# A decode-and-prompt trunk on eight cores: the sample's convolution state is stored and its pooling state loaded between the halves of the last convolution group

### Which function is being tuned?

```python
def pool_mixer(p, buf, start_pos, w_pg, pool_scale):
    pp = jnp.concatenate([buf, p], axis=1)                          # (Bt, L+15, W_B)
    cs = jnp.cumsum(pp.astype(jnp.float32), axis=1)
    ...
    return out, pp[:, -POOL_BUF:]

def short_conv(xc, bg, cg, buf, conv_w):
    L = xc.shape[1]
    cx = cg * xc
    cp = jnp.concatenate([buf, cx], axis=1)                         # (Bt, L+2, W_C)
    y = conv_w[0] * cp[:, 0:L] + conv_w[1] * cp[:, 1:L + 1] + conv_w[2] * cp[:, 2:L + 2]
    return bg * y, cp[:, -CONV_BUF:]

def trunk_layer(x, pool_buf, conv_buf, ...):
    h = rmsnorm(x, pre_g)
    proj = jnp.einsum('bld,de->ble', h, w_in)                       # (Bt, L, IN_TOTAL)
    u, v, z_a, p, z_b, xc, bg, cg, z_c = jnp.split(proj, IN_SPLITS, axis=-1)
    a_out, vn = chunk_gmlp(u, v, v_g, w_s, b_s)
    b_out, new_pool = pool_mixer(p, pool_buf, start_pos, w_pg, pool_scale)
    c_out, new_conv = short_conv(xc, bg, cg, conv_buf, conv_w)
    mix = jnp.concatenate([a_out * silu(z_a), b_out * silu(z_b), c_out * silu(z_c)], axis=-1)
    return x + rmsnorm(einsum(mix, w_out), post_g), new_pool, new_conv, vn
```

### What was edited?

In each layer the store of the sample's convolution state and the load of its pooling state into the same tile are issued between the first and the second half of the last convolution group, not behind the whole stage. The small store of the prompt's state (`nsc_p`) stays where it was and so comes after them.

```diff
@@ c_stage
                 c_pairs(l, c, 0, pa, pb, [], [lambda: prep(0)], vn_t)
+                if c == 5:
+                    sp_dma(nsc_s[l], samp[:, 0:6 * SB * 10], [R["samp"]], [], d_out)
+                    sp_dma(samp, sp_in[l], [], [R["samp"]] + R_sx, d_c["samp"])
                 c_pairs(l, c, 1, pa, pb, [lambda: prep(1)], [], vn_t)
@@ layer loop
             c_stage(l, pr)
             sp_dma(nsc_p[l], stc[:].rearrange("p a b -> p (a b)"), [R["stc"]], [], d_out)
-            sp_dma(nsc_s[l], samp[:, 0:6 * SB * 10], [R["samp"]], [], d_out)
-            sp_dma(samp, sp_in[l], [], [R["samp"]] + R_sx, d_c["samp"])
             job = b_stage(l)
```

### What did one profiled run look like?

How to read it: one execution, slowest core, us unless ns; L and a number is a source line. 1 busy time by engine, 2 the same in 40 slices (tenths; PEclk the granted TensorE clock), 3 DMA queues, 4 the chain that set the end, 5 groups by cost and what they waited for, 6 DMA issues and landing times.

```text
span 1899.0 us, 33476 instructions; the slowest of 8 cores (1872.1 to 1899.0 us)
## 1 busy us (share of the span) xinstructions
PE 1824.1 (96%) x9842; PEld 904.3 (48%) x10040; DVE 1538.0 (81%) x2416; ACT 902.6 (48%) x1746; POOL 392.7 (21%) x698
## 2 busy tenths in 40 slices
PE   6899999999899999989999999999999999999998
PEld 3445444444455444444455544444445554444443
DVE  4788898778778888877878888877787888887776
ACT  4445565335444566534444556543444445663332
POOL 4601000114350000201444000020246100002011
PEclk9999999999999999999999999999999999999999
DMA  9723332728942222463884232253586222227144
GB/s 230 139 34 56 45 45 39 134 80 208 208 109 44 54 36 45 66 117 114 196 216 81 40 59 45 40 102 92 147 212 168 43 50 39 37 45 138 65 163 166
DMA packets 132037, 187.43 MB, mean 99 GB/s; under 512 B 71442, under 2 KB 77202, under 8 KB 131860
## 3 DMA queue, kind: packets, MB, share of 16 engines
q0 software_dynamic: 41040, 71.39, 25.2%
q1 hardware_dynamic: 90820, 113.89, 20.7%
HBM read 198.79 MB, written 42.35 MB: 127 GB/s over the span
## 4 chain that ended last, share of the span: by engine, by line
PE 81%; DMA 6%; DVE 5%; issue 4%; ACT 2%; POOL 1%; SPq 0%; DVEq 0%; ACTq 0%; POOLq 0%; another core or an unknown queue 0%
PE ps L657 42%; PE ps L1161 14%; PE ps L456 13%; PE ps L529 8%; DMA sb_samp<-sp_in 2%; DVE sb_ar L435 2%; PE ps L1173 1%; PE ps L748 1%; DVE sb_ar L431 1%; DMA nsc_s<-sb_samp 1%; ACT sb_ar L427 1%; DMA x_mid<-sb_ar 1%; POOL sb_stats L449 1%; DMA sb_mix<-w_v 1%; PE ps L1057 1%
## 5 line engine op out<-in xcount | busy, mean ns | idle before, releaser
L427 ACT ACTIVATE sb_ar<-ps 128x512 f32<-128x512 f32 (+3 forms) x774 | 488.3, 639 | 590.8 <-PE ps L657 353.1
L456 PE MATMUL ps<-sb_hT,sb_ring 128*128 128x128 bf16 (+1 forms) x2408 | 339.6, 289 | 21.0 <-ACT sb_samp L427 16.1
L657 PE MATMUL ps<-sb_wout,sb_ring 128*128 128x512 bf16 x1115 | 290.1, 379 | 2.0
L657 PE MATMUL ps<-sb_hT,sb_ring 128*128 128x512 bf16 x1116 | 289.7, 379 | 1.7
L456 PEld LDWEIGHTS ps<-sb_hT,sb_ring 128*128 128x128 bf16 x2432 | 193.4, 99 | 179.1 <-issue 29.7
L431 DVE TENSOR_TENSOR sb_ar<-sb_ar 128x512 f32<-128x512 f32 (+5 forms) x332 | 256.5, 773 | 23.0 <-DVE sb_ar L431 13.1
L393 POOL DMA_DIRECT2D sb_ring<-w_t x176 | 96.3, 547 | 865.1 <-PE ps L657 385.5
L529 PE MATMUL ps<-sb_mix,sb_hT 128*128 128x512 bf16 (+1 forms) x1064 | 182.8, 331 | 13.6 <-DVE sb_mix L562 5.2
L1161 PE MATMUL ps<-sb_wout,sb_mix 128*128 128x512 bf16 x755 | 176.8, 379 | 5.0 <-DVE ps L1111 4.3
L449 POOL TENSOR_TENSOR sb_stats<-sb_stats,sb_neghalf 128x1 f32<-128x1 f32 x204 | 172.4, 845 | 30.6 <-POOL sb_stats L447 1.0
L657 PE MATMUL ps<-sb_wout,sb_tex 128*128 128x512 bf16 x650 | 170.9, 380 | 3.5 <-DVE sb_tex L642 2.1
(11 more groups left out here) (117 smaller groups left out, 2187.2 us busy)
## 6 DMA issues: line engine op xcount, KB each, us to landing
sb_ring<-w_t POOLq DMA_DIRECT2D x176, 256.0 KB, 3.9
x_mid<-sb_ar SPq DMA_DIRECT2D x51, 512.0 KB, 6.4
sb_ar<-x_mid SPq DMA_DIRECT2D x51, 512.0 KB, 4.4
sb_wout<-w_out POOLq DMA_DIRECT2D x64, 256.0 KB, 18.4
sb_ar<-x_in SPq DMA_DIRECT2D x25, 512.0 KB, 5.6
y_o<-sb_ar SPq DMA_DIRECT2D x17, 512.0 KB, 2.8
sb_mix<-w_v POOLq DMA_DIRECT2D x32, 192.0 KB, 8.9
sb_wout<-x_in SPq DMA_DIRECT2D x9, 512.0 KB, 8.6
```

The costliest lines, as they stand in the source:

```text
L427: return emit(ACT, lambda a: a.activation(out=out, in_=in_, func=func, scale=scale, **kw), reads=reads, writes=writes, extra=extra)
L456: ins = pe.matmul(bank(b, n), lhsT=wa.ap[:, k, :], rhs=hT[:, k, c0:c0 + n], start=(k == 0), stop=(k == 7))
L657: ins = pe.matmul(bank(b), lhsT=lhs[:, k, :], rhs=rhs[0][:, k, :], start=(first and k == 0), stop=(k == 3), skip_group_check=not first)
```

### What were the times without the change?

| | |
|---|---|
| time, median of 3 | 1900.86 us (1892.5 to 1902.54) |
| profiled execution: time, span of the slowest core (6) | 1900.46 us, 1899.0 us |
| spans of the eight cores, 0 to 7 | 1895.1, 1892.5, 1890.2, 1887.6, 1882.9, 1872.1, 1899.0, 1878.3 us |
| TensorE (PE) busy on core 6 | 1824.1 us (96%) |
| VectorE (DVE) busy | 1538.0 us (81%) |
| ScalarE (ACT) busy | 902.6 us (48%) |
| chain that ended last, by engine | PE 81%, DMA 6%, DVE 5%, issue 4% |
| of it `samp` load, `samp` store | 2%, 1% |

### Faster or slower?

The edit saved 0.98% of the run time.

The changed kernel is faster by one per cent: against the kernel before on the same chip the ratio is 0.9902, 95% interval 0.9879 to 0.9926. Two of its four runs (2121.22 and 2133.19 us) fell in a slow state of the chip, in which the cores of a die run at a lower clock, and are left out; the other two took 1883.08 and 1875.75 us, where the kernel before took 1900.8 us in the median of four.

What follows compares the result with a forecast made beforehand. Bound by TensorE waiting on a late store and load of one tile: core 0's 1895.1 us less 10.2 us of waits and perhaps 4 us of clock gives 1881 us, range 1872 to 1891; core 6 about 1877 us.

Steps and rivals of the forecast that it cites:

- the seam: Between convolution and pooling in each layer: store then load on one tile, 6.37 and 9.44 us in the last layer.
- 31 us of room for 16 us of transfers: Last layer: from the last scratch reader's start, 1702.8 us, to the ScalarE copy needing the load, about 1733.8 us.
- The rival by which the two transfers delay weight tiles: Last convolution half and pooling: 1.2 MB delays weight loads, TensorE waits some 7 us per layer, about 1913 us; slower 0.03.
- The clock: TensorE behind the seam's waits: granted clock 0.50 for 4 us in layers 2 and 3, about 2 us lost each.
- The forecast of 1881 us: Slowest core's time: core 0, from 1895.1 us, regains 10.2 us of waiting and perhaps 4 us of clock.

### Why was the prediction right?

**What bounds the seam.** The prediction said that the store and the load of the sample's state, one behind the other because they share a tile, end so late that TensorE runs out of banks of its output memory, and that both would land in time if issued earlier. This was right, and is the main cause of the gain: the two transfers were issued so late that TensorE waited 16.1 us on core 6 in the four layers (3.1 to 10.7 us on the others); with both issued earlier that wait is gone, and the four pooling stages take 216.9 us on core 6 in place of 241.6. With one more load on the chain at the old place the wait grew to 51.3 us and the slowest core took 1936.4 us in place of 1899.0.

**Why they were late.** The prediction did not ask what held the two transfers back; it moved them between the two halves of the last convolution group and counted on that place. The place is not what matters: with all three transfers left behind the stage and only the prompt's small store put behind the other two, the ratio was 0.9893 (0.9846 to 0.9940), within the noise the same as with the change (0.9902). SyncE issued the three in their order; the small store waited for a VectorE copy at the end of the stage, and the two large ones stood behind it with their inputs ready 17 to 24 us earlier. This didn't alter the number, but it is the real reason.

**Room in the new place.** The prediction estimated 31 us of room for 16 us of transfers. Right and on the safe side: in the last layer of core 6 the load took 4.2 us there, not 9.44, and three loads in a row were still in time. The rival by which the two transfers delay weight tiles (1913 us) didn't come up: TensorE waited for no weight tile in the pooling stages, even with 1.5 MB more per layer.

**The clock.** The prediction gave 6 to 7 us on core 6, and perhaps 4 us on core 0, to TensorE's lower clock behind the waits. TensorE's busy time in the four pooling stages fell by 7.7 us on core 6 and by 6.9 us on core 0 (222.61 to 215.72). On core 5, where no stage had shown a lower clock, it fell by 1.7 us all the same. Taking that off leaves, as an estimate, 6 us for the clock on core 6, which is what was forecast, and 5 us on core 0. So the mechanism was right; what the sum lacked for core 0 is the 3 us between its 4 us and the 6.9 us measured. No pooling stage of any core shows a lower clock after the change. The page "TensorE: Matmul & The Clock Gate" of the Trainium skill (HAM oscillation — how this bites in real kernels) says that waits for DMA between bursts of matmuls put the array back to half clock; the trace agrees where TensorE's wait for the copy, itself released by the load, was long: 0.50 behind waits of 4.7 and 4.1 us on core 6. It shows too that the length of the wait alone doesn't decide: the wait of 3.4 us in layer 4 of the same core was followed by 1.00, while on core 0, with waits of 2.0 to 3.2 us, the granted clock of all four stages was 0.97.

**Who is slowest.** The forecast of 1881 us came from core 0, with core 6 at 1877. In the profiled execution core 0 ended at 1867.5 us, as its stages gave back 17.3 us and it also took 10.3 us less outside them; core 6 ended at 1882.0 us, because of the 24.7 us that its stages gave back it lost 8.5 us between them, where waits and a lower clock fell. The time came out near (1883.08 and 1875.75 us), but with the wrong core at its end: that it lay within a few us of 1881 us is in part luck. The weak step is that spans of single cores from one execution were treated as fixed: the stretches between the pooling stages took 399.9 to 406.2 us, differing from core to core and from execution to execution, though in the mean of the cores they hardly moved with the change (1204.8 us for the three before, 1206.2 us after). What decides, in a given run, which core they fall on stays open.

### What carries over to other kernels?

Read an issuing engine's queue as a queue: ask of each transfer on the chain of waits not only what it waits for but what stands ahead of it, and issue first what is ready first and needed first. Here a 6 KB store that waited for the end of a stage held back 1.2 MB of transfers on which TensorE soon waited. The page "DMA: Bandwidth & Descriptors" of the Trainium skill (Rules for kernel authors) advises to issue a transfer early and wait for it late; here "early" needed only a swap of lines.

Where a serial chain shows as a short wait, the wait is only what is left after the work that can run ahead: here 16 us of transfers cost waits of 3.4 to 4.7 us a layer on core 6. With the store alone issued early, and the load still late, the waits of the eight cores fell from 73.2 to 15.1 us and the ratio was 0.9933; with a second load behind the first, 9 us more on the chain cost nearly 9. And count what follows a wait, too: on core 6 the gain in the stages was 24.7 us for 16.1 us of listed waits.

### What was not expected of the hardware?

The same 736 KB load took 4.0 to 5.1 us in the new place (DMA share 0.51 while it ran in the last layer of core 6, its own bytes included), and before, beside the output weights, 8.3 to 12.1 us (DMA share 1.06 in that layer).

Even a wait without any drop of the clock costs more than its own length. In the first layer before, core 5 waited 1.67 us for the copy at a granted clock of 1.00 throughout, and the stage took 2.7 us longer than after (56.88 us against 54.19). The next lines show where part of it lies: two more short waits follow in the wake of the first.

```profile
342.35 0.61 PE L456 MATMUL ps<-sb_hT,sb_ring 128*128 128x128 bf16 x8 [1.67 <-ACT sb_samp L427]
342.83 0.38 PE L1057 MATMUL ps<-sb_mix,sb_wpg 128*128 128x512 bf16 x1
343.43 1.89 PE L456 MATMUL ps<-sb_hT,sb_ring 128*128 128x512 bf16 x8 [0.22 <-ACT sb_ar L427]
345.56 0.22 PE L1057 MATMUL ps<-sb_mix,sb_wpg 128*128 128x128 bf16 x1 [0.24 <-DVE sb_mix L435]
```

The waits sum to 2.13 us. The rest is busy time of TensorE, 54.75 us against 54.19; what makes it longer was not tested.
